# Head squares of q and k moved to ScalarE, and the routing's small weights asked for in the norm's stage

### What does this kernel compute?

```python
def rms_norm(x, g, eps=NORM_EPS):
    xf = x.astype(jnp.float32)
    y = xf * lax.rsqrt(jnp.mean(xf * xf, axis=-1, keepdims=True) + eps)
    return (y * g.astype(jnp.float32)).astype(x.dtype)
...
    # sparse attention, 8 heads of 128 (q, k), 16 index heads of 64
    q = rope(rms_norm(q.reshape(B, S, DSA_HEADS, DSA_HEAD_DIM), q_gain), pos)
    k = rope(rms_norm(k.reshape(B, S, DSA_HEADS, DSA_HEAD_DIM), k_gain), pos)
    q_idx = rope(q_idx.reshape(B, S, IDX_HEADS, IDX_DIM), pos)
    k_idx = rope(k_idx[:, :, None, :], pos)[:, :, 0]
...
    # mixture of experts: t is the normed input of the second half of the block
    grp_prob = jax.nn.softmax((t @ w_route_group).astype(f32) + b_route_group.astype(f32), axis=-1)
    p_grp, g_sel = lax.top_k(grp_prob, 1)
    exp_logits = ((t @ w_route_expert).astype(f32) + b_route_expert.astype(f32))
```

### What does the change do?

ScalarE computes the 32 squares (q and k, two tiles, eight heads) with the sum accumulated, once q and k have landed; VectorE no longer squares and sums, and waits for a count of 32. The five loads of the routing (two weights, two biases, masks) are issued by SyncE at the head of the norm's stage, ahead of the modulation chunks, into buffers that live through both stages.

```diff
                 @block.scalar
                 def _(sc):
+                    sc.wait_ge(qk_in, 32)
+                    for a in range(2):
+                        for t in range(T):
+                            for h in range(NH):
+                                at = slice(h * HD, (h + 1) * HD)
+                                nc.scalar.activation(rot[:, 1, t, at] if a == 0 else sq1[:, t, at], qk[:, a, t, at], ACT.Square,
+                                                     accum_out=ss[:, a, t, h:h + 1]).then_inc(squared, 1)
                     root(nc, ss[:], rs[:], asked, rooted)
...
                     ve.wait_ge(qk_in, 32)
-                    for a in range(2):
-                        sq = rot[:, 1]
-                        step(nc.vector.tensor_tensor(sq, qk[:, a], qk[:, a], ALU.mult))
-                        ins = nc.vector.tensor_reduce(ss[:, a], heads(sq, NH), AX.X, ALU.add)
-                        step(ins)
+                    ve.wait_ge(squared, 2 * T * NH)
                     step(nc.vector.tensor_scalar(ss[:], ss[:], 1.0 / HD, 1e-6, ALU.mult, ALU.add))
...
+class RouteInputs:
...
+    def load(self, sp):
+        w, b, d = self.w, self.b, self.d
+        sp.dma_start(w[:, :, 0:NG], d["w_route_group"][0].rearrange("(k p) n -> p k n", p=P)).then_inc(self.w_in, 16)
+        sp.dma_start(w[:, :, NG:], d["w_route_expert"][0].rearrange("(k p) n -> p k n", p=P)).then_inc(self.w_in, 16)
+        sp.dma_start(b[:, 0:NG], row(d["b_route_group"])).then_inc(self.b_in, 16)
+        sp.dma_start(b[:, NG:], row(d["b_route_expert"])).then_inc(self.b_in, 16)
+        sp.dma_start(self.masks[:], d["consts"][:, RT0:NCONST]).then_inc(self.masks_in, 16)
...
             @block.sync
             def _(sp):
+                inputs.load(sp)
                 ada.load(sp, 96)
...
             @block.sync
             def _(sp):
-                sp.dma_start(w[:, :, 0:NG], d["w_route_group"][0].rearrange("(k p) n -> p k n", p=P)).then_inc(w_in, 16)
-                sp.dma_start(w[:, :, NG:], d["w_route_expert"][0].rearrange("(k p) n -> p k n", p=P)).then_inc(w_in, 16)
-                sp.dma_start(b[:, 0:NG], row(d["b_route_group"])).then_inc(b_in, 16)
-                sp.dma_start(b[:, NG:], row(d["b_route_expert"])).then_inc(b_in, 16)
-                sp.dma_start(masks[:], d["consts"][:, RT0:NCONST]).then_inc(masks_in, 16)
                 sp.wait_ge(ordered, 1)
                 chip.ring.first(sp, expert_chunk(sp, rt, source))
```

More of the change, by code:

```diff
@@ L694, in sparse_attention @@
                                     "turned", "left"))
-            qi = rot[:, 0]
+            qi, squared, sq1 = rot[:, 0], st.sem("squared"), sb("sq1", [P, T, AW])
             heads = lambda a, n: a.rearrange("p t (h c) -> p t h c", h=n)
@@ L1566, with __init__, normed_parts @@
 SLOTS = AT[3] + CAP[3]
-def normed_parts(chip, name, x, y, parts, gain, ada):
+class RouteInputs:
+    def __init__(self, chip, st):
+        self.d = chip.dram
+        self.w, self.b = st.sb("w", [P, KT, NG + NE]), st.sb("b", [P, NG + NE])
+        self.masks = st.sb("masks", [P, NCONST - RT0])
+        self.w_in, self.b_in, self.masks_in = (st.sem(n) for n in ("w_in", "b_in", "masks_in"))
+    def load(self, sp):
[5 more added lines that the diff above has]
+        sp.dma_start(self.masks[:], d["consts"][:, RT0:NCONST]).then_inc(self.masks_in, 16)
+def normed_parts(chip, name, x, y, parts, gain, ada, inputs):
     nc, bank = chip.nc, chip.psum
@@ L1652, in expert_chunk, with route @@
     return chunk
-def route(chip, y, rt, back, gain, ada, source):
+def route(chip, y, rt, back, gain, ada, inputs, source):
     nc, d, bank = chip.nc, chip.dram, chip.psum
@@ L1659, in route @@
     with Stage(chip, "route") as st:
-        w, b = st.sb("w", [P, KT, N]), st.sb("b", [P, N])
+        w, b, masks, w_in, b_in, masks_in = inputs.w, inputs.b, inputs.masks, inputs.w_in, inputs.b_in, inputs.masks_in
         w_parts = [st.sb(f"w_{n}", [P, KT, N], F32R) for n in ("hi", "lo")]
-        masks = st.sb("masks", [P, NCONST - RT0])
         lgT = st.sb("lgT", [N, S])
@@ L1673, in route @@
         slots = st.sb("slots", [P, T, SLOTS])
-        (w_in, b_in, masks_in, w_hi, w_lo, made, copied, turned, dve, gone, exps, picked, counted, slotted, weighed,
+        (w_hi, w_lo, made, copied, turned, dve, gone, exps, picked, counted, slotted, weighed,
          backs, gathered, hi_made, lo_made) = (
-            st.sem(n) for n in ("w_in", "b_in", "masks_in", "w_hi", "w_lo", "made", "copied", "turned", "dve", "shifted",
+            st.sem(n) for n in ("w_hi", "w_lo", "made", "copied", "turned", "dve", "shifted",
                                 "exps", "picked", "counted", "slotted", "weighed", "backs", "gathered", "hi_made",
@@ L3301, in program @@
             y = actT[:].rearrange("p (t k) s -> p t (k s)", t=T)
[L3302 to L3306, removed]
+            with Stage(chip, "rin") as rin:
+                inputs = RouteInputs(chip, rin)
+                normed_parts(chip, "norm_ffn", x1, y, rt.parts, gain("g_ffn"), ada, inputs)
+                he, sums = y[:, 0, 0:T * FE].rearrange("p (t n) -> p t n", t=T), y[:, 1]
+                back = y[:, 0, T * FE:T * FE + (NG - 1) * S].rearrange("p (r s) -> p r s", s=S)
+                ada.end(96)
+                route(chip, y, rt, back, gain("g_ffn"), ada, inputs, src["moe"])
             experts(chip, x1, rt, back, he, sums, ada, y[:, 0, D - 2 * P:], modc, squares, src["moe"], src["stream"])
```

### What did one profiled run look like?

One profiled execution on the slowest core, in us unless ns is written; L12 is line 12 of the kernel. 1 busy time (PEld: TensorE's weight loads), 2 busy tenths in 40 slices (PEclk: granted clock), 3 DMA queues, 4 the chain that ended last, 5 costly groups with the idle time before them and its releaser, 6 DMA issues. The chain is left out here.

```text
span 3359.6 us, 44472 instructions
## 1 busy us (share of the span) xinstructions
PE 3094.1 (92%) x17864; PEld 2458.6 (73%) x17864; DVE 2102.3 (63%) x2357; ACT 1491.6 (44%) x1730; POOL 20.0 (1%) x10
## 2 busy tenths in 40 slices
PE   8999477879699999999899998899998999999997
PEld 8999333858477776666678886787776788888886
DVE  5555645545386868687646866765565755555565
ACT  4444122113275656565434455455534444444443
POOL 0000000200000000000000000000000000000000
PEclk9999797989899999999999999999999999999999
DMA  7777799246687878788267663475666555555552
GB/s 228 210 207 213 278 373 354 94 187 229 229 307 266 316 240 317 246 304 284 101 209 233 214 212 132 138 258 184 223 238 210 190 186 185 184 185 186 186 187 75
DMA packets 358299, 738.77 MB, mean 220 GB/s; under 512 B 19977, under 2 KB 118422, under 8 KB 344583
## 3 DMA queue, kind: packets, MB, share of 16 engines
q1 hardware_dynamic: 342916, 711.64, 62.4%
q10 hardware_dynamic: 15236, 25.06, 2.0%
HBM read 710.00 MB, written 26.65 MB: 219 GB/s over the span
## 5 line engine op out<-in xcount | busy, mean ns | idle before, releaser
L280 DVE TENSOR_TENSOR moe_w_lo<-ring,moe_w_hi 128x1024 fp32r<-128x1024 f32 x384 | 464.0, 1223 | 172.9 <-ACT moe_w_hi L270 163.7
L280 DVE TENSOR_TENSOR mx_w_lo<-ring,mx_w_hi 128x1024 fp32r<-128x1024 f32 (+1 forms) x288 | 347.4, 1210 | 303.4 <-ACT mx_w_hi L270 299.3
L270 ACT CAST moe_w_hi<-ring 128x1024 fp32r<-128x1024 f32 x384 | 402.3, 1049 | 283.5 <-PE psum L296 279.7
L280 DVE TENSOR_TENSOR mlp_w_lo<-ring,mlp_w_hi 128x1024 fp32r<-128x1024 f32 x256 | 313.5, 1225 | 293.6 <-ACT mlp_w_hi L270 292.5
L270 ACT CAST mx_w_hi<-ring 128x1024 fp32r<-128x1024 f32 (+1 forms) x288 | 297.5, 1037 | 443.4 <-PE psum L296 425.4
L270 ACT CAST mlp_w_hi<-ring 128x1024 fp32r<-128x1024 f32 x256 | 268.5, 1049 | 418.2 <-PE psum L296 418.2
L296 PE MATMUL psum<-mx_w_hi,mx_a_hi 128*128 128x496 f32 (+1 forms) x1024 | 405.9, 396 | 6.6 <-DVE mx_w_lo L280 4.1
L296 PE MATMUL psum<-mx_w_hi,mx_a_lo 128*128 128x496 f32 (+1 forms) x1024 | 398.3, 389 | 0.0
L296 PE MATMUL psum<-mx_w_lo,mx_a_hi 128*128 128x496 f32 (+1 forms) x1024 | 398.1, 389 | 0.0
L280 DVE TENSOR_TENSOR proj_w_lo<-ring,proj_w_hi 128x628 fp32r<-128x628 f32 x192 | 155.8, 814 | 153.2 <-ACT proj_w_hi L270 153.2
L296 PE MATMUL psum<-proj_w_hi,proj_a_lo 128*128 128x314 f32 x768 | 238.8, 311 | 0.0
(11 more groups left out here) (600 smaller groups left out, 5593.9 us busy)
## 6 DMA issues: line engine op xcount, KB each, us to landing
ring<-in_w_ada SPq DMA_DIRECT2D x96, 1024.0 KB, 12.1
ring<-in_w_e_gate SPq DMA_DIRECT2D x64, 1024.0 KB, 5.8
ring<-in_w_e_up SPq DMA_DIRECT2D x64, 1024.0 KB, 6.4
ring<-in_w_e_down SPq DMA_DIRECT2D x64, 1024.0 KB, 5.2
ring<-in_w_up SPq DMA_DIRECT2D x64, 1024.0 KB, 5.4
ring<-in_w_down SPq DMA_DIRECT2D x64, 1024.0 KB, 5.0
ring<-in_w_in SPq DMA_DIRECT2D x64, 992.0 KB, 5.1
ring<-in_w_in SPq DMA_DIRECT2D x96, 628.0 KB, 4.1
```

Source lines behind the costliest of these rows:

```text
L270: self.nc.scalar.copy(self.w[0][:, self._half(j, half), :, 0:cols], ring.buf[:, slot, ks, 0:cols]).then_inc(self.hi_done, 1)
L280: self.nc.vector.tensor_tensor(self.w[1][:, q, :, 0:cols], self.ring.buf[:, j % self.slots, ks, 0:cols], self.w[0][:, q, :, 0:cols].bitcas ...
```

### How long did it take before?

| What | Before |
|---|---|
| median of 3 runs | 3364.91 us (3360.34 to 3365.63) |
| profiled execution: its time, its span | 3361.41 us, 3359.6 us |
| busy share of the span: TensorE, VectorE, ScalarE | 92%, 63%, 44% |
| DMA: bytes, mean rate | 738.77 MB, 220 GB/s |
| norm_ffn: first square on ScalarE starts | 848.0 us |
| the nine modulation chunks from 846.5 us: SyncE's time for one issue, last issue | 0.328 us, 855.3 us |
| DMA rate in 852-864, 864-868, 868-872, 872-876 us | 424 to 428, 424, 296, 42 GB/s |
| routing: first weight load issued | 864.2 us |
| routing: cast of the weights, subtraction | 0.46 us, 0.49 us |

### What happened to the run time?

New time over old: 0.9957, so close to no change.

| What | Before | After |
|---|---|---|
| median (lowest to highest) | 3363.02 us (3359.53 to 3365.63, 5 runs) | 3348.65 us (3346.21 to 3350.48, 5 runs) |
| ratio, 95% interval | | 0.9957 (0.9943 to 0.9972) |
| profiled execution: its time, its span | 3361.41 us, 3359.6 us | 3350.04 us, 3348.2 us |
| VectorE, ScalarE busy | 2102.3 us, 1491.6 us | 2093.1 us, 1501.3 us |

The kernel became 14.4 us faster, 0.43%; the interval holds 9.4 to 19.2 us. VectorE gave up 9.2 us of work, and ScalarE took on 9.7.

The account below looks back on a forecast made before the run. TensorE, busy 92%, waits for chains of small steps in two serial stretches, so time won there should reach the end: 3364.9 - 3.5 (squares) - 11 (routing) = 3350.4, say 3350 us, between 3344 and 3357.

Parts of the forecast that it names:

- The squares: Attention's head: 32 squares on ScalarE take about 12.6 us, done near 387.0 instead of 390.8; 3.5 us gained.
- The routing's wait: Routing, ahead of the logits: with weights in place only a cast and a subtraction remain; logits begin 11 us earlier.
- the old wait: Routing: TensorE idle 15.05 us before the logits, weights asked for only after the norm's stage, expert issue taking 8.33 us.
- The chunks' delay: Norm's stage: eight modulation chunks queue behind about 10.6 us of small issues, land by about 880; little is lost.
- The root's table load: Attention's head: a table load for the root after the squares would take part of the 3.5 us.
- The way to slower: Small packets hold chunks until 890 us, routing keeps 1.5 us, each square costs 0.58 us: 3367 us; slower 0.03.
- That time won in a serial stretch reaches the end: Attention's head and routing: both stretches are serial, so time won or lost there should reach the kernel's end.

### Why was the prediction right, and which of its terms were off?

The measured 3348.65 us lies 1.4 us below the forecast of 3350 us. The main cause of the gain is the routing: its weights were asked for behind modulation chunks that had not all landed, and are now asked for ahead of the 8 MB of them. TensorE's idle time before the logits fell from 15.05 to 3.75 us, and with this half of the change alone the kernel took 3355.04 us against 3364.0. The squares on ScalarE are the smaller part: alone they gave 3360.7 us. That the sum came so close is in part luck: the interval of the gain is 9.4 to 19.2 us, the squares brought 5.1 us in the trace where 3.5 were forecast, and the two halves measured alone add up to 12.3 us where 14.5 were forecast.

**The routing's wait (forecast 11 us).** With the weights already there, only a cast and a subtraction were to stand ahead of the logits. This held: TensorE's idle time there fell by 11.3 us. Within norm and routing the way to the experts' first cast fell from 74.5 to 61.6 us, 12.8 us; against an execution with the old loads and the squares moved (72.3 us) it is 10.7. The second figure is the fairer one: the profiled execution before ran the logits in 8.3 us, the one after in 7.3, but the one with the old loads and the squares moved needed only 7.0 after 14.90 us of idle time, so the shorter logits are no gain of the change that could be shown. In times the half is worth 9.0 us, with 5.7 to 13.5 in the interval.

**Why the order matters.** The forecast charged the old wait to a late request and a slow issue of 8.33 us. The request was late, but the issue was slow because of what was queued ahead of it: ahead of the chunks the same load is issued in 2.93 us, and put behind them, in the same earlier stage, it took 15.76 us, with TensorE idle for 14.05 us and the kernel at 3364.23 us against 3364.0. In each of five executions the issue ended 0.2 to 0.4 us before the last chunk queued ahead of it landed (872.92 and 873.2 us before, 846.50 and 846.8 after). To ask one stage earlier, without the place ahead of the chunks, bought nothing that the times could show. What the late request alone would cost, with nothing queued ahead of it, wasn't tried.

**The chunks' delay (forecast 10.6 us of small issues ahead of them, little of it lost).** The small issues took only 5.4 us (843.14 to 848.56), since the slow one had become short. The chunks' products still take 7.07 us without a gap, so nothing was lost there. The conclusion held, and the size was off by half. The forecast had the chunks land by about 880 us and their products end at 881.6; the last chunk landed at 872.4 us and the products ended at 875.49, so the two did come close.

**The squares (forecast 3.5 us).** The mechanism held: ScalarE began the squares when q and k had landed (374.48 us), and not 7 us later, when VectorE had rotated the index vectors (381.47 us before). But the term was mis-sized. The forecast took 0.39 us for one square from an activation with a bias in a tile; a square without one follows after 0.29 us, so that 32 take 9.4 us and not 12.6. VectorE went on at 384.04 us and not near 387; before, it was 390.77. The root's table load, which the forecast named as a possible cost, did come behind the squares and took back 0.93 us (VectorE waits 1.28 us for the root, before 0.35). The Trainium skill, "ScalarE: Activation LUTs", section "What ACT_TABLE_LOAD costs", states about 1283 ns for the load itself, and the trace agrees with 1.28 us. The score loop begins 5.1 us earlier, 5.3 with the squares alone. In times the squares alone are worth 3.3 us, with 0.3 to 6.7 in the interval, so the runs cannot tell 3.5 from 5.

**The way to slower.** Neither of its conditions came true: the chunks were not late for their products, and a square did not cost 0.58 us. The time given for it, about 3367 us, is also more than its two prices make: 3364.9, less 1.5 for the routing, plus 2.2 for squares that end at 393 instead of 390.8, is 3365.6 us.

**That time won in a serial stretch reaches the end.** This held on the median: the two stretches became 5.1 and 10.7 to 12.8 us shorter, 15.8 to 17.9 together, and the gain of 14.4 us, with 9.4 to 19.2 in its interval, agrees with that. In the single profiled pair the lead shrank from 17.7 us at the experts to 11.4 at the end, but in stretches of unchanged code, and an execution with only the routing's loads moved, which reached the experts at the same time, lost 3.1 us less. Behind the experts' first cast TensorE was busy for 8.0 us more after than before, with the same number of products, and its granted clock in the mixers was lower; the lost 6.3 us are no cost of the change that could be shown.

The whole gave 14.4 us and the two halves alone add up to 12.3; with these intervals they agree.

### What carries over to other kernels?

A small load that a later stage needs should go into the queue ahead of bulk prefetches, and not only into an earlier stage: look at the issue time of the same load, since a slow issue can be the backlog in front of it, and compare its end with the landing of the last transfer ahead of it. Work that waits only for its inputs can be moved to an engine that idles at that time, even where that engine needs about as long for it; look then at which automatic table load the move puts on the path. Where executions of unchanged code differ by more than the effect, compare the lengths of the stages that the change touches, and not their start times.

### What did the runs show of the hardware?

- One load of 128 KB, 16 columns of every row, held SyncE for 2.93 us, 8.33 us or 15.76 us while it was issued. In all five profiled executions that issue ended 0.2 to 0.4 us before the last 1 MB chunk queued ahead of it had landed.
- The stretch from the first score product to the norm's stage, with the same code in all five kernels, took from 411.6 us (only the routing's loads moved; mean granted clock 0.91) to 421.0 us (those loads put behind the chunks; 0.89). TensorE's busy time in it went from 339.8 to 347.2 us. This spread is wider than the squares' whole gain.
- With accumulation, the accumulator's read of 0.19 us overlaps the squares on either side: it starts 0.20 us after its square, and the next 128x128 square starts 0.09 us after it, 0.29 us after the one before.
